# A hybrid encoder trunk on eight cores: attention items dealt to other places of the dense parts

## The diff under test

The transposes `t1` of a tile go out one tile later. A cost of 20 (`CHAIN`) stands behind the last `ln1b`, the last `ln2b` and the last `gate` of a part, so that `spread` puts items there; `("none",)` is a unit without work that only carries the cost and is dropped from the list. Seven items in place of four stand behind the fence.

```diff
-    OPEN, FILLED = 11, 6
+    OPEN, FILLED, CHAIN = 11, 6, 20
@@ dense_units
             if 1 <= k <= n:
                 yield 0, ("ln1b", k - 1)
+            if k == n:
+                yield CHAIN, ("none",)
             if k < n:
                 yield OPEN, ("wo", k, 1)
                 yield 0, ("ln1", k)
-            if 1 <= k <= n:
-                yield 3, ("t1", k - 1)
+            if k >= 2:
+                yield 3, ("t1", k - 2)
@@
             if k >= 4:
-                yield 0, ("ln2b", order[k - 4])
+                yield CHAIN if k == n + 3 else 0, ("ln2b", order[k - 4])
@@
             if k == 2:
-                yield 0, ("gate", 21)
+                yield CHAIN, ("gate", 21)
@@ PLAN
-    for n, it in enumerate(range(k0, k0 + 4)):
+    for it in range(k0, k0 + 7):
         PLAN += [("u", it), ("v", it)]
-    k0 += 4
+    k0 += 7
@@
-        PLAN += list(spread([(c, ("d", s) + u) for c, u in dense_units(s)], item_tokens(k0, k1)))
+        PLAN += [t for t in spread([(c, ("d", s) + u) for c, u in dense_units(s)], item_tokens(k0, k1)) if t[2:] != ("none",)]
         k0 = k1
-    PLAN += [("d", 3) + u for _, u in dense_units(3)]
+    PLAN += [("d", 3) + u for _, u in dense_units(3) if u != ("none",)]
```

## The computation

```python
    x = layer_norm(DN_ALPHA * x + mix, ln1_g, ln1_b)             # mix = [ro, so] @ w_o
    x = layer_norm(DN_ALPHA * x + memory_attention(x, mem_k, mem_v, w_q_mem, w_o_mem), ln2_g, ln2_b)
    f, conv_state = conv_ffn(x, conv_past, w_up, conv_w, conv_b, w_down)
    x = layer_norm(DN_ALPHA * x + f, ln3_g, ln3_b)

def stick_breaking_block(q, k, v, q_pos, k_pos):
    z = jnp.einsum('bhqd,bhkd->bhqk', q, k).astype(jnp.float32) * (SB_DH ** -0.5)
    valid = k_pos[None, :] < q_pos[:, None]
    log_fail = jnp.where(valid, jax.nn.log_sigmoid(-z), 0.0)
    after = lax.cumsum(log_fail, axis=3, reverse=True) - log_fail
    a = jnp.where(valid, jnp.exp(jax.nn.log_sigmoid(z) + after), 0.0)
    return jnp.einsum('bhqk,bhkd->bhqd', a, v.astype(jnp.float32)).astype(v.dtype)
```

## Where the time went without the edit

| | |
|---|---|
| median of 3 runs | 2366.29 us (2365.23 to 2389.13) |
| profiled execution | 2362.1 us, span 2360.6 us |
| spans of the cores | 2349.9 to 2360.6 us |
| granted clock, mean by core | 0.887 to 0.893 |
| TensorE, ScalarE, VectorE busy | 78%, 61%, 58% |
| the chain that ended last | PE 46%, DVE 15%, ACT 14%, issue 14%, DMA 9% |

### Profiler output for the unedited kernel

The page is one execution under the profiler, slowest core; times in us unless marked ns, Lnnn a source line. Parts: engine busy times, 40 slices in busy tenths (PEclk is TensorE's granted clock), DMA queues, the critical chain, the costliest instruction groups (busy, mean ns, idle before and its releaser), DMA issues.

```text
span 2360.6 us, 39064 instructions; the slowest of 8 cores (2349.9 to 2360.6 us)
## 1 busy us (share of the span) xinstructions
PE 1852.7 (78%) x10495; PEld 855.5 (36%) x10676; DVE 1363.2 (58%) x2885; ACT 1435.4 (61%) x2296; POOL 212.5 (9%) x224
## 2 busy tenths in 40 slices
PE   5998576788777587777877888898888788866795
PEld 2554243444334233333332343333334333323342
DVE  2332575455565345685657646766645666574686
ACT  1222242255566476676766788998688898833462
POOL 1000000000000000021111000211000111100131
PEclk9999787789897798898988899999898999987897
DMA  9898572011112554345534411322330221241332
GB/s 164 190 232 210 104 123 48 19 40 42 40 35 49 170 101 108 92 94 126 137 76 125 143 39 56 108 72 81 125 99 1 90 90 56 79 154 61 111 142 80
DMA packets 60816, 230.82 MB, mean 98 GB/s; under 512 B 7152, under 2 KB 25152, under 8 KB 43584
## 3 DMA queue, kind: packets, MB, share of 16 engines
q0 software_dynamic: 18704, 87.41, 19.8%
q1 hardware_dynamic: 37552, 138.79, 17.0%
q10 hardware_dynamic: 4352, 2.10, 0.3%
HBM read 223.79 MB, written 59.64 MB: 120 GB/s over the span
## 4 chain that ended last, share of the span: by engine, by line
PE 46%; DVE 15%; ACT 14%; issue 14%; DMA 9%; DVEq 1%; ACTq 1%; POOL 1%; SPq 0%; POOLq 0%
PE PS L895 9%; PE PS L506 7%; PE PS L993 6%; ACT ARENA L1178 4%; PE PS L854 4%; PE PS L887 4%; PE PS L838 3%; PE PS L858 3%; ACT ARENA L1174 2%; PE PS L873 2%; DMA ARENA<-xmt 2%; ACT ARENA L1343 1%; PE PS L841 1%; DVE ARENA L1816 1%; DVE ARENA L1710 1%
## 5 line engine op out<-in xcount | busy, mean ns | idle before, releaser
L895 PE MATMUL PS<-ARENA 128*128 128x512 bf16 (+1 forms) x2037 | 427.0, 362 | 69.6 <-DVE ARENA L1780 45.6
L1174 ACT ACTIVATE ARENA<-PS 128x1024 f32<-128x1024 f32 (+4 forms) x333 | 299.8, 900 | 153.2 <-PE PS L841 85.9
L1272 ACT ACTIVATE ARENA<-PS 128x1024 bf16<-128x1024 f32 (+3 forms) x320 | 287.5, 898 | 67.5 <-PE PS L858 58.5
L1178 ACT ACTIVATE ARENA<-ARENA 128x1024 bf16<-128x1024 f32 (+4 forms) x333 | 310.3, 932 | 1.3
L506 PE MATMUL PS<-ARENA 128*128 128x512 bf16 (+1 forms) x1055 | 268.0, 408 | 38.3 <-DVE ARENA L1368 12.5
L895 PEld LDWEIGHTS PS<-ARENA 128*128 128x128 bf16 x2080 | 188.3, 102 | 287.5 <-issue 116.1
L1680 DVE TENSOR_TENSOR ARENA<-ARENA 128x1024 bf16<-128x1024 bf16 (+3 forms) x288 | 175.3, 609 | 123.1 <-ACT ARENA L1178 86.0
L1333 ACT ACTIVATE ARENA<-PS,CONVP 128x512 f32<-128x512 f32 (+1 forms) x220 | 151.6, 699 | 112.5 <-PE PS L895 93.3
L993 PE MATMUL PS<-ARENA 128*128 128x512 bf16 (+1 forms) x732 | 185.7, 400 | 28.8 <-DVE ARENA L1816 27.8
L838 PE MATMUL PS<-ARENA,KT 64*128 64x512 bf16 (+3 forms) x640 | 161.8, 372 | 54.7 <-ACT ARENA L1272 53.5
L854 PE MATMUL PS<-ARENA,C 128*128 128x512 bf16 (+3 forms) x603 | 174.9, 369 | 18.7 <-ACT ARENA L1178 13.0
(11 more groups left out here) (192 smaller groups left out, 2246.6 us busy)
## 6 DMA issues: line engine op xcount, KB each, us to landing
ARENA<-w_up SPq DMA_DIRECT2D x30, 1024.0 KB, 5.8
ARENA<-lnp POOLq DMA_DIRECT2D x24, 512.0 KB, 7.3
ARENA<-w_dn SPq DMA_DIRECT2D x12, 1024.0 KB, 6.0
ARENA<-w_up POOLq DMA_DIRECT2D x10, 1024.0 KB, 10.3
w_up<-ARENA SPq DMA_DIRECT2D x10, 1024.0 KB, 6.4
xur<-ARENA SPq DMA_DIRECT2D x8, 1024.0 KB, 16.3
ARENA<-xur SPq DMA_DIRECT2D x8, 1024.0 KB, 6.1
ARENA<-xo POOLq DMA_DIRECT2D x16, 512.0 KB, 7.4
```

The costliest lines, as they stand in the source:

```text
L895: ins = pe.matmul(PS[:, b, 0:n], wslot(*wkey)[:, kc, fc * 128:(fc + 1) * 128], XT[:, kc, c0:c0 + n], start=kc == 0, stop=kc == 7)
L1174: act.activation(out=EXPZ_of(z, rows), in_=z, func=AF.Exp, scale=0.125).then_inc(*mark("expz", *key))
L1178: act.activation(out=sp, in_=EXPZ_of(z, rows), func=AF.Ln, bias=1.0, scale=1.0).then_inc(*mark("sp", *key))
L1272: act.activation(out=ATT[it["x"]][:, :, it["q0"]:512], in_=z_of(it), func=AF.Exp, scale=0.125).then_inc(*read_mark("z", *it["job"]))
```

## A guess before measuring

TensorE was taken to bound the dense parts wherever it has work, standing still behind norms and last gates. Filled waits -15, transposes -1 and +3, fence items +1 gave -12 us, so 2354 us, range 2338 to 2368.

## Timing with the edit

The kernel now needs 0.56% more time.

| | before | after |
|---|---|---|
| median of 5 runs | 2368.97 us | 2379.53 us (2376.53 to 2384.92) |
| ratio, 95% interval | | 1.0056 [1.0034, 1.0078] |
| profiled execution | 2362.1 us | 2376.53 us, span 2374.9 us |
| spans of the cores | 2349.9 to 2360.6 us | 2356.3 to 2374.9 us |

The change makes the kernel slower by 0.56%.

The account below looks back on a forecast made before the run.

Parts of the forecast that it names:

- TensorE stands still behind the norms and the last gate of each part: Second half's dense parts: TensorE waits 52.9 us for norms' casts, 27.8 us for gates; 50.5 us reachable at nine places.
- about half of 30 us: Nine waits: roughly 15 items move in, each freeing at most 1.97 us of TensorE work; 30 us at best, 15 counted.
- VectorE's queue order: At each filled wait, the second item's running sum stands behind the norm or gate, ends late and delays the transpose.
- the items' order and work stay the same: Items dealt among the dense parts' matmuls: their order and work stay the same; no term for it in the sum.
- three more items at the fence cost about 1 us net: Behind the fence: at most 9.9 us cost, less 5.9 us from dense parts and VectorE's 3.33 us wait: about 1 us lost.
- the 3.3 us wait for rows: Behind the fence: VectorE's 3.33 us wait for the tokens' rows goes, offsetting part of the three items' cost.
- The 5.9 us that I took back from the dense parts: Dense parts: the three more items behind the fence take 5.9 us out of them.
- the later transposes cost about 2 us on balance: Transposes one tile later: save about 1 us in the last part, lose 3 us through ScalarE copies before query projections elsewhere.
- The strongest way to the other side: Second items push every chain on by 2 us and the fence's three items run exposed, eating the gain: about 2372 us.

## Review

### Why the prediction was wrong

The main cause, outright: the seven items behind the fence, with the added costs, shift where every later item falls, and in the first dense part they put 12 of 22 up-projection channels in one piece between two items. (A channel there is four projections, a mixed and a full one for each of its halves a and g; the better place for an item is between the halves.) Moving that part's items by half a channel, and nothing else, took the changed kernel from 2379.53 to 2349.37 us (ratio to the kernel before 0.9929 in place of 1.0056). Going back from seven items to four and nothing else, which leaves no channel in one piece, gave 0.9925. I forecast 2354 us, range 2338 to 2368, and a small gain. In the kernel before 8 channels stood in one piece, so against it that stretch (second norm to the end of the first part) lost only 6.7 us of a net 13.9 us; 5.4 us went into the start of the dense work and 13.9 us into memory attention in parts 2 and 3, and the third part's up and down projections gained 10.5 us.

**That TensorE stands still behind the norms and the last gate of each part, and that the change fills nine such waits in the first three parts: right.** Its waits for the norms' casts fell from 52.9 to 29.0 us over the span and those for the gates from 27.8 to 12.4 us.

**That about half of 30 us comes out of it, 15 us: wrong.** With the nine waits filled in the kernel before and its list otherwise kept, the ratio was 1.0011 [0.9992, 1.0031]: no gain, at best 0.1%. The nine waits shrank by 40.1 us, the waits of the items' scores for ScalarE grew by 26.1 us, and those of the up projections for ScalarE by 5.9 us; the other 8 us were not traced. An item brings three ScalarE passes of about 1.0 us with it and steps at 3.29 us when it has no dense matmuls beside it. Taken from among matmuls, where its passes are hidden, and put beside another item, it waits for ScalarE instead. The reason I gave, VectorE's queue order, plays a small part at most: in the changed kernel TensorE's wait for the running sum grew only from 7.5 to 13.1 us, that of the scores for ScalarE from 53.5 to 74.5 us.

**That nothing else changes, since the items' order and work stay the same: the step that failed.** Order and work did stay, but I took where the items fall among the dense units to be neutral, at nothing in the sum. It isn't: with the item between a channel's a and g, item to item takes mostly 8.1 to 8.8 us, with the channel in one piece mostly 11.4 to 12.5. Putting 15 channels in one piece, by a cost of 12 ahead of the up projections in the kernel with four items, made that stretch 47.3 us longer, 7.2 us of which memory attention gave back. Over the eight lists that ran, the stretch took 299.1 to 305.5 us with none to 2 channels in one piece, 324.3 and 327.4 with 9 and 8, 334.1 with 12, 351.6 with 15. In such a channel the gate's product waits 3.38 us on VectorE for ScalarE, which has the item's passes first, the taps that free a bank stand behind the product, and TensorE waits 3.85 us. Nearly half of the price against the order with no channel in one piece is the clock: over two such channels it was granted at 0.80 and the same matmuls were busy 15.0 us, in the other order 1.00 and 12.5 us; a 512-column matmul took 0.44 us at the lower level (1.2 GHz) right behind the wait, and 0.24 us at the full one (2.4 GHz). The Trainium skill, "TensorE: Matmul & The Clock Gate", section "A second HAM failure mode: psum-queue depth-cycling", tells of this: short idle times between groups of matmuls that cycle through banks make the clock go back and forth between its levels. The trace agrees in that the clock is lower where the waits between such groups are longer, 0.89 against 0.96 over the stretch, with TensorE busy 263.5 against 247.5 us for the same matmuls; but the shorter idle times, 0.78 to 1.37 us, left it at 1.00 here, and the low level came with the waits of 3.85 us. Against the kernel before, whose clock was already at 0.88 there (busy 263.1 us), the loss in that stretch was waiting alone: 57.6 us for the taps in place of 47.5.

**That three more items at the fence cost about 1 us net: the term that was mis-sized by this step.** With the rest of the change kept, seven items against four cost 1.3%, about 31 us (ratios 1.0056 and 0.9925). The price at the place itself was near the one in my sum, 9.9 us less the 3.3 us wait for rows: the start of the first part grew by 5.7 us with the seven items alone in the kernel before, and by 8.5 us against four items in the changed one (5.4 us against the kernel before). It holds only one item more (16 for 15 with the kernel before), as two of the part's own go. The 5.9 us that I took back from the dense parts did not show as a gain; the shift of all later items cost 29.8 us in the first part's long stretch instead (304.3 us with four, 334.1 us with seven).

**That the later transposes cost about 2 us on balance: nothing clear.** Alone they gave 2360.13 us, in a single execution, where the kernel before took 2359.3 to 2363.01 us.

**The strongest way to the other side** was named as the second items and the fence, 2372 us. The direction came true, mostly for another reason: nothing in it spoke of where the items fall.

**What stays open.** Memory attention in parts 2 and 3 grew by 6.0 and 7.9 us, with the same 25 items in each as before. The filled waits alone bring 3.2 and 4.6 of that; the rest wasn't separated. With four items it was nearly as large (108.7 and 117.9 us), and with the later transposes alone it was absent (105.1 and 109.4 us). The third part's up and down projections gained 10.5 us, 6.0 us of which is gone with four items (248.1 us); why that place is better was not tried. There 1 channel of 22 is in one piece in the changed kernel and 11 with four items, which fits in direction; but the kernel before, with 7, took 252.6 us and the seven items alone, with 11, took 252.8, so the count doesn't explain it. Nor does it explain the second part, where the seven items alone took 258.4 us with 9 and the changed kernel 248.3 with 10. The seven items alone therefore made no faster kernel (2377.25 us in a single execution), though the first part's long stretch fell to 305.5 us.

### What to carry to other kernels

When work is dealt into a list by a running cost, any edit of a cost or a start moves every later piece. Before pricing the edit itself, print the list before and after and compare where pieces fall in the repeating body; beware of a gap that is worth exactly one period of that body, for then every repetition has the same, possibly worst, place. Here, filling an idle engine's waits with work that then stood behind ScalarE gave no gain; look for work whose other engines are free at that place.

### What the runs showed of the hardware

Waits of 0.78 to 1.37 us between two groups of matmuls, two a channel, left the clock at full (1.00 over 16.9 us, 512-column matmuls 0.24 us). One wait a channel, of 3.85 us in one and 4.11 us in the next, was followed by matmuls of 0.44 us, with a mean clock of 0.80 over 23.0 us. Between these two orders the total wait for the taps differed by only 17.2 us over some 300 us of work, yet the clock nearly doubled its price: 16.0 us more busy time for the same matmuls. The cost is not the same from every start: between 8 and 12 channels in one piece the clock stayed at 0.88 and 0.89.
